# A retrieval layer's expert rows gathered by rank: first ranks 1 to 8, then 9 to 16

## Chip, cores and metric

The kernel runs on the 8 cores of one Trainium2 chip. Times are device microseconds of the slowest core, from one launch. 256 tokens of width 1024 pass through two transformer blocks, and each core ends with 32 tokens of its own.

## The reference, as far as it matters here

The last part of the second block is a PEER layer. For each token there are 8 heads. Each head makes two queries, scores them against two sets of 128 sub-keys, takes the 16 best of each set, adds them to 16 x 16 candidates, and takes the 16 best of those. Every winner names one of 16384 experts.

```
s = jnp.einsum('chpk,pnk->chpn', q, sub_keys)
sv, si = lax.top_k(s, K)                                  # K = 16
cand = sv[:, :, 0, :, None] + sv[:, :, 1, None, :]
cand_id = si[:, :, 0, :, None] * PEER_NKEYS + si[:, :, 1, None, :]
top_v, top_pos = lax.top_k(cand, K)                       # of 256
eid = jnp.take_along_axis(cand_id, top_pos, axis=-1)
gate = jax.nn.softmax(top_v, axis=-1)
act = jax.nn.gelu(jnp.einsum('cd,chkd->chk', xc, expert_u[eid]))
y = jnp.einsum('chk,chkd->cd', gate * act, expert_v[eid])
```

An expert is a row u (1024 float32) and a row v (1024 float32). A core needs 32 tokens x 8 heads x 16 ranks = 4096 experts of 8 KB.

## The kernel before, in words

Everything up to the queries of this layer is the same in both kernels and is not described.

**Stages and gathers.** The 128 partitions hold 4 heads x 32 tokens, so the 8 heads are two stages. A search finds 16 experts for each partition. A gather is one indirect DMA of GpSimd (L2324), which fetches 128 experts, one a partition: 4 heads x 2 tokens x 16 ranks. A stage has 16 gathers (FETCHES), both have 32, numbered i. The table in memory has u and v of an expert side by side, so that a row of a gather is 8 KB, and the tile `experts[b]` is 128 x 2 x 1024, 1 MB. There are 7 such buffers; gather i goes to buffer i % 7 and waits until sum i - 7 has been made (`expert_used`), and the first gather of each stage waits for that stage's indices (`experts_known`).

**The search** (`find_experts`, L2169) runs on VectorE. It waits until TensorE has scored the keys of a stage (banks 0 and 1 hold the scores of stages 0 and 1). `top16` finds the 16 best of a row in two rounds: MAX8 gives the eight largest, FIND_INDEX8 their places, MATCH_REPLACE8 lowers them in a copy, and MAX8 and FIND_INDEX8 work on the copy. It is done on both score rows, and once more on the 256 sums (`cand`). The winner's place is split into two numbers of 4 bits; these are turned into key numbers by comparing with an iota (L2188), multiplying with the keys (L2191) and adding up (L2193), each over 2 x 16 x 16 elements; keys give the expert (L2195). `turn_of`, a mask by token parity, and a 32 x 32 transpose bring the indices of a gather into one column (L2199 to L2205).

**The gates.** `lower_best` and `find_gates` make the softmax, with the exponentials on ScalarE (`gate_exps`), and put the gates into `gate_t` by the same mask and transpose.

**One gather's use.** TensorE multiplies a 0/1 matrix `spread` with the tokens h2 (`spread_tokens`, L1165), so that each of the 128 partitions has its token's row in two PSUM banks: banks 2 and 3 for even i, 0 and 1 for odd. VectorE multiplies that with u and adds up (`find_dots`, L2165). ScalarE makes gelu and multiplies with the gate into `weigh` (L1602, L1604). TensorE multiplies `weigh` with v, in four quarters, and adds all gathers up in bank 4 (`sum_experts`, L1178).

**The order of the programs.** It is written out by hand for each engine. VectorE: search 0, `lower_best`, the rest of `h2_both` (L2225, two halves), gates 0, search 1 with the dots of gather 0 in its middle, gates 1, then dots 1 to 31. TensorE: spread 0, 12 filler products (`keep_busy`), sum 0, 12 more, wait for the indices of both stages, spread 1 and 2, and then in turn sum i and spread i + 2. ScalarE loads the gelu table, weighs gather 0, loads exp and gelu again for the gates of stage 1, and weighs the rest. GpSimd has nothing but the gathers left: it filled `weigh` and the four parts of `spread` (L2314) some 55 us before.

**The end.** After sum 31 VectorE multiplies with a gain and adds the residual (L2238, L2240), a norm follows, and SyncE stores 128 KB.

Of the kernel before, what the change touches and what calls it, by code (L numbers as in the profile page):

```python
# [9 lines left out]
P = 128  # L10
T = 256
TT = T // P
D = 1024
# [24 lines left out]
TOKENS_HERE = P // (HEADS_HERE * TOPK)  # L38
FETCHES = OWN // TOKENS_HERE
# [186 lines left out]
def build(nc, x_d, kept_d, tiles_d, experts_d, cols_d, const_d, const1_d, att_d, gate_w_d, f1_d, f23_d, f4_d,  # L226
# [63 lines left out]
    with ExitStack() as rest:  # L290
# [23 lines left out]
        spread = sb("spread", [FETCHES, HEADS_HERE, TOKENS_HERE, TOPK], rest, F32R)  # L314
# [16 lines left out]
        by_turn, expert_t = sb("by_turn", [TOKENS_HERE, TOPK], rest), sb("expert_t", [OWN], rest)  # L331
        expert_i = sb("expert_i", [STAGES, FETCHES], rest, U32)
        gate_t = sb("gate_t", [STAGES, OWN], rest)
# [170 lines left out]
    def spread_bank(i):  # L504
        return 0 if i % 2 else 2
# [23 lines left out]
    def tensor_program():  # L529
# [635 lines left out]
        def spread_tokens(i):  # L1165
            if i >= 2:
                nc.tensor.wait_ge(dotted, i - 1)
            for part in range(2):
                to_slots = spread[0:2 * OWN, i % FETCHES, :, :, :].rearrange("p a b c -> p (a b c)")
                step = mm(banks[spread_bank(i) + part][:, :], to_slots, h2_both[0:2 * OWN, half(part)], start=True, stop=True)  # L1170
# [4 lines left out]
        def sum_experts(i):  # L1175
            nc.tensor.wait_ge(weighed, i + 1)
            for q in range(QUARTERS):
# [17 lines left out]

    def scalar_program():
# [399 lines left out]
        def weigh_experts(i):  # L1596
            stage, pair = i // FETCHES, i % FETCHES
            if pair == 0:
                nc.scalar.wait_ge(gates_turned, stage + 1)
            at, tokens = slice(i, i + 1), slice(pair * TOKENS_HERE, (pair + 1) * TOKENS_HERE)  # L1600
# [3 lines left out]
            act(weigh[:, i, tokens], gate_t[:, stage, tokens], ACT.Copy, scale=gelus[:, at]).then_inc(weighed, 1)  # L1604
# [3 lines left out]
        weigh_experts(0)  # L1608
# [3 lines left out]
        for i in range(1, STAGES * FETCHES):  # L1612
# [5 lines left out]
    def vector_program():  # L1618
# [519 lines left out]
        def top16(n, src, rest, values, indices):  # L2138
            for r in range(n):
                step = nc.vector.max(values(r, 0), src(r))  # L2140
            step.then_inc(vector_chain, 1)
            nc.vector.wait_ge(vector_chain, chain())
            for r in range(n):
                nc.vector.max_index(indices(r, 0), values(r, 0), src(r))
                step = nc.vector.match_replace(rest(r), values(r, 0), src(r), LOWEST)
            step.then_inc(vector_chain, 1)
            nc.vector.wait_ge(vector_chain, chain())
            for r in range(n):
                step = nc.vector.max(values(r, 1), rest(r))
            step.then_inc(vector_chain, 1)  # L2150
            nc.vector.wait_ge(vector_chain, chain())
            for r in range(n):
                step = nc.vector.max_index(indices(r, 1), values(r, 1), rest(r))
            step.then_inc(vector_chain, 1)
            nc.vector.wait_ge(vector_chain, chain())

        def eight(a):
            return lambda r, n: a[:, r, 8 * n:8 * n + 8]

# [9 lines left out]
        def find_experts(stage):  # L2169
            nc.vector.wait_ge(keys_scored, 2 * stage + 2)  # L2170
            top16(2, lambda r: banks[stage][:, chunk(2 + r)], lambda r: left[:, r, :], eight(top_v), eight(top_i))
            square_of = [P, TOPK, TOPK]
            tt(cand[:, 0, :].rearrange("p (a b) -> p a b", a=TOPK), top_v[:, 0, :].unsqueeze(2).to_broadcast(square_of),
# [353 lines left out]
```

## Time and profile before

| | us |
|---|---|
| median of 3 runs (lowest, highest) | 569.41 (568.99, 569.55) |
| the profiled execution | 569.44 |
| its span, core 3, the slowest | 567.9 |
| spans of cores 0, 1, 2 | 566.5, 560.1, 565.2 |
| spans of cores 4, 5, 6, 7 | 567.6, 563.1, 567.4, 563.5 |
| busy, TensorE | 508.6 (90%) |
| busy, VectorE | 395.9 (70%) |
| busy, ScalarE | 290.1 (51%) |
| busy, GpSimd | 105.6 (19%) |
| queue of GpSimd's DMAs | 38.36 MB, 20.0% of 16 engines' span |

The table is read from the profile of core 3. Busy shares are means over the whole span, and the part that changes is its last fifth, from about 445 us on. Each core's times count from its own first instruction, so the same event stands at different times on two cores.

### The profile page before, as it was taken

Reading aid. Unit: us, or ns where it says so; the run is one execution under the profiler, and the core shown is the slowest. Engines: PE = TensorE matmul, PEld = TensorE weight load, DVE = VectorE, ACT = ScalarE, POOL = GpSimd, SP = SyncE. Lnnn points to the kernel's source line nnn. Section 1 sums busy time; section 2 is a strip of 40 time slices with the busy share of each in tenths; the row PEclk is TensorE's granted clock in tenths of the full one; section 3 lists DMA queues with packets and bytes.
Section 4 is the critical chain, followed back from the end, with each engine's and each line's share of the span. In section 5 each row is a group of like instructions: output and inputs, shape, how many; then the busy total and the mean of one; then the engine's idle time right before and its main releaser. Section 6 shows DMA issues by size and latency. Waiting matters only on the chain.

```text
span 567.9 us, 9060 instructions; the slowest of 8 cores (560.1 to 567.9 us)
## 1 busy us (share of the span) xinstructions
PE 508.6 (90%) x3393; PEld 395.2 (70%) x3393; DVE 395.9 (70%) x748; ACT 290.1 (51%) x689; POOL 105.6 (19%) x118
## 2 busy tenths in 40 slices
PE   4997999999999989999999999999999777676774
PEld 3876776666789979999999998978776562222221
DVE  3887998746996688989888888568861675443433
ACT  4748343594653559989996454454452123111112
POOL 1100110300500213434330010022200052332300
PEclk9999899999999999999999999999999976555555
DMA  8867956352310899989989999852899479999993
GB/s 219 286 216 237 305 169 187 114 178 83 100 50 1 233 333 304 316 279 326 318 289 332 318 317 338 257 184 59 295 338 335 165 224 330 338 347 338 342 342 116
DMA packets 33659, 139.95 MB, mean 246 GB/s; under 512 B 3845, under 2 KB 4112, under 8 KB 29392
## 3 DMA queue, kind: packets, MB, share of 16 engines
q1 hardware_dynamic: 27648, 100.66, 55.0%
q0 software_dynamic: 5680, 38.36, 20.0%
q8 instruction: 27, 0.44, 0.4%
q10 hardware_dynamic: 288, 0.36, 0.3%
q14 instruction: 16, 0.13, 0.1%
HBM read 139.24 MB, written 0.13 MB: 245 GB/s over the span
## 4 chain that ended last, share of the span: by engine, by line
PE 62%; DMA 16%; DVE 13%; ACT 4%; issue 3%; POOL 1%; SPq 0%; DVEq 0%; ACTq 0%
PE psum L577 19%; DMA experts<-in_experts,expert_i 14%; PE psum L576 9%; PE psum L533 6%; PE psum L535 6%; PE psum L534 6%; DVE w_lo L1626 2%; DMA mixT<-in_x 2%; PE psum L683 2%; PE psum L1063 1%; PE psum L1178 1%; PE psum L690 1%; PE psum L1054 1%; PE psum L1101 1%; ACT w_hi L1209 1%
## 5 line engine op out<-in xcount | busy, mean ns | idle before, releaser
L1626 DVE TENSOR_TENSOR w_lo<-ring,w_hi 128x512 fp32r<-128x512 f32 x94 | 67.8, 761 | 22.7 <-ACT w_hi L1209 22.1
L533 PE MATMUL psum<-h,w_hi 128*128 128x256 f32 (+1 forms) x256 | 77.2, 302 | 4.4 <-DVE w_lo L1626 3.8
L577 PE MATMUL psum<-ff,w_hi 128*128 128x440 f32 x256 | 80.0, 373 | 0.0
L577 PE MATMUL psum<-h,w_hi 128*128 128x440 f32 x256 | 79.3, 372 | 0.0
L2165 DVE CUSTOM_DVE_ANT_0 experts<-experts,psum 128x1024 f32<-128x1024 f32 x32 | 39.0, 1221 | 54.5 <-DMA experts<-in_experts,expert_i 52.1
L534 PE MATMUL psum<-h,w_hi 128*128 128x256 f32 (+1 forms) x256 | 72.7, 284 | 0.0
L535 PE MATMUL psum<-h,w_lo 128*128 128x256 f32 (+1 forms) x256 | 72.5, 283 | 0.0
L576 PE MATMUL psum<-ff,w_lo 128*128 128x220 f32 x248 | 66.3, 267 | 0.0
L1626 DVE TENSOR_TENSOR w_lo<-ahead,w_hi 128x512 fp32r<-128x512 f32 x78 | 52.8, 712 | 17.3 <-ACT w_hi L1209 15.8
L1209 ACT CAST w_hi<-ring 128x512 fp32r<-128x512 f32 x96 | 55.4, 617 | 10.6 <-PE psum L535 6.2
L576 PE MATMUL psum<-h,w_lo 128*128 128x220 f32 x224 | 60.1, 268 | 0.1
L533 PEld LDWEIGHTS psum<-h,w_hi 128*128 128x128 f32 x256 | 50.0, 195 | 11.8 <-issue 9.1
L1178 PE MATMUL psum<-experts,weigh 128*32 128x256 f32 x256 | 33.7, 619 | 27.1 <-ACT weigh L1604 25.4
L534 PEld LDWEIGHTS psum<-h,w_hi 128*128 128x128 f32 x256 | 50.2, 196 | 1.5 <-issue 1.4
L2324 POOL DMA_INDIRECT experts<-in_experts,expert_i x32 | 30.2, 944 | 111.0 <-PE psum L1178 55.3
L535 PEld LDWEIGHTS psum<-h,w_lo 128*128 128x128 f32 x256 | 50.1, 196 | 0.0
L577 PEld LDWEIGHTS psum<-ff,w_hi 128*128 128x128 f32 x256 | 47.6, 188 | 2.9
L1209 ACT CAST w_hi<-ahead 128x512 fp32r<-128x512 f32 x78 | 45.2, 623 | 8.3 <-PE psum L577 7.5
L576 PEld LDWEIGHTS psum<-ff,w_lo 128*128 128x128 f32 x248 | 47.4, 191 | 1.4 <-DVE w_lo L1626 0.6
L577 PEld LDWEIGHTS psum<-h,w_hi 128*128 128x128 f32 x256 | 46.1, 188 | 3.0 <-issue 0.8
L1602 ACT ACTIVATE gelus<-dots 128x1 f32<-128x1 f32 x32 | 6.5, 203 | 80.5 <-DVE dots L2165 80.5
L2300 POOL TENSOR_TENSOR ff<-square,ff 128x220 fp32r<-128x220 f32 x32 | 33.0, 1031 | 61.9 <-ACT ff L1459 61.9
(402 smaller groups left out, 997.6 us busy)
## 6 DMA issues: line engine op xcount, KB each, us to landing
ring<-in_tiles SPq DMA_DIRECT2D x73, 512.0 KB, 6.7
ahead<-in_tiles SPq DMA_DIRECT2D x68, 512.0 KB, 7.5
more_ring<-in_tiles SPq DMA_DIRECT2D x47, 512.0 KB, 7.3
const<-in_const POOLq DMA_DIRECT2D x1, 1592.0 KB, 11.7
mixT<-in_x SPq DMA_DIRECT2D x2, 512.0 KB, 8.5
const<-in_const POOLq DMA_DIRECT2D x2, 512.0 KB, 7.3
xT<-in_x_kept SPq DMA_DIRECT2D x1, 880.0 KB, 6.5
f<-in_filt_w POOLq DMA_DIRECT2D x1, 512.0 KB, 5.1
```

The source lines that it names most:

```text
L533: mm(out, weight[0], moving[0], start=start, stop=False, skip_group_check=skip)
L534: mm(out, weight[0], moving[1], start=False, stop=False, skip_group_check=skip)
L535: return mm(out, weight[1], moving[0], start=False, stop=stop, skip_group_check=skip)
L576: mm(banks[bank][:, KEPT_COLS], w[1], both[:, 0, :], start=False, stop=False)
L577: step = mm(banks[bank][:, 0:2 * KEPT], w[0], both, start=begin, stop=last and c == DC - 1)
L683: step = mm(bank, matrix[:, t, :], ks[:, o, t, :], start=t == 0, stop=t == TT - 1)
L1178: step = mm(banks[4][quarter_rows(q), 0:QUARTER], weigh[:, i, :], experts[i % BUFFERS][:, 1, quarter(q)], start=i == 0, stop=i == STAGES * ...
L1209: nc.scalar.copy(w_hi[:, turn(j) % 2, half(n)], tile_of(j)[:, half(n)]).then_inc(tile_rounded, 1)
L1626: tt(w_lo[:, turn(j) % 2, half(n)], tile_of(j)[:, half(n)], w_hi[:, turn(j) % 2, half(n)], ALU.subtract).then_inc(rest_by_vector, 1)
L2165: nc.vector.tensor_tensor_reduce(in_rows, in_rows, psum[:, HALF * spread_bank(i):HALF * (spread_bank(i) + 2)], 1.0, 0.0, ALU.mult, ALU.add ...
L2300: tt(ff_lo[:, n, :], square[:, n % RING, KEPT_COLS], ff_hi[:, n, :], ALU.subtract).then_inc(ff_rest, 1)
L2324: nc.gpsimd.indirect_dma_start(experts[b][:, :, :].rearrange("p a n -> p (a n)"), None, experts_d, bass.IndirectOffsetOnAxis(expert_i[:, s ...
```

## The change

A gather is now 4 heads x 4 tokens x 8 ranks. Gathers 0 to 7 of a stage bring ranks 1 to 8 of its 32 tokens (8 turns of 4 tokens), gathers 8 to 15 bring ranks 9 to 16; a stage still has 16 gathers of 128 rows, and seven buffers stay.

The search is cut in two. `first_experts` takes the best eight of each score row, adds them to 8 x 8 candidates, takes the eight best, and hands over eight indices a partition. `more_experts` then does what is left: the second rounds on the scores, all 256 candidates, the first eight lowered in a copy, the next eight, and their indices. Both end in `choose_experts`, whose passes over 2 x 8 x 8 and 2 x 8 x 16 elements take the place of those over 2 x 16 x 16, and which has one more addition, as four tokens share a gather. `experts_known` and `gates_turned` count four times instead of two.

VectorE's order becomes: first half of search 0, the rest of `h2_both`, second half of search 0, gates 0, dots 0 and 1, first half of search 1, dots 2 and 3, second half of search 1 with dots 4 and 5 in it, gates 1, dots 6 to 31. The tokens of odd gathers are spread into banks 6 and 7 instead of 0 and 1, which hold scores. TensorE spreads gathers 0 and 1, makes 12 filler products in place of 24, and goes into its loop. ScalarE weighs six gathers before it turns to the gates of stage 1.

The last gather is fetched by two DMAs, u and then v, each 128 rows of 4 KB; its dots wait for the first, and TensorE waits for the second (`late_loaded`).

The diff, without the lines removed from the search, which stand in the listing above:

```diff
@@ -35,8 +35,10 @@
-TOKENS_HERE = P // (HEADS_HERE * TOPK)
-FETCHES = OWN // TOKENS_HERE
+RANKS = TOPK // 2
+TOKENS_HERE = P // (HEADS_HERE * RANKS)
+TURNS = OWN // TOKENS_HERE
+FETCHES = 2 * TURNS
...
@@ -311,7 +313,8 @@
-        spread = sb("spread", [FETCHES, HEADS_HERE, TOKENS_HERE, TOPK], rest, F32R)
+        spread = sb("spread", [TURNS, HEADS_HERE, TOKENS_HERE, RANKS], rest, F32R)
+        sb("spread_end", [TURNS * P - 2 * OWN], rest)
...
@@ -502,7 +505,7 @@
-        return 0 if i % 2 else 2
+        return 6 if i % 2 else 2
...
@@ -1174,20 +1177,17 @@
         nc.tensor.wait_ge(peer_x_rest, 2)
         def sum_experts(i):
             nc.tensor.wait_ge(weighed, i + 1)
+            if i == STAGES * FETCHES - 1:
+                nc.tensor.wait_ge(late_loaded, 48)
             for q in range(QUARTERS):
                 step = mm(banks[4][quarter_rows(q), 0:QUARTER], weigh[:, i, :], experts[i % BUFFERS][:, 1, quarter(q)],
                           start=i == 0, stop=i == STAGES * FETCHES - 1)
             step.then_inc(expert_used, 1)
         spread_tokens(0)
-        keep_busy(6, 12)
-        sum_experts(0)
-        keep_busy(6, 12)
-
-        nc.tensor.wait_ge(experts_known, STAGES)
         spread_tokens(1)
-        spread_tokens(2)
-        for i in range(1, STAGES * FETCHES):
+        keep_busy(5, 12)
+        for i in range(STAGES * FETCHES):
             sum_experts(i)
             if i + 2 < STAGES * FETCHES:
                 spread_tokens(i + 2)
@@ -1594,22 +1594,23 @@
         gate_exps(0)
         def weigh_experts(i):
-            stage, pair = i // FETCHES, i % FETCHES
-            if pair == 0:
-                nc.scalar.wait_ge(gates_turned, stage + 1)
-            at, tokens = slice(i, i + 1), slice(pair * TOKENS_HERE, (pair + 1) * TOKENS_HERE)
+            stage, ranks, turn_here = i // FETCHES, i // TURNS % 2, i % TURNS
+            if turn_here == 0:
+                nc.scalar.wait_ge(gates_turned, i // TURNS + 1)
+            at, tokens = slice(i, i + 1), slice(turn_here * TOKENS_HERE, (turn_here + 1) * TOKENS_HERE)
             nc.scalar.wait_ge(dotted, i + 1)
             act(gelus[:, at], dots[:, at], ACT.Gelu).then_inc(scalar_chain, 1)
             nc.scalar.wait_ge(scalar_chain, chain())
-            act(weigh[:, i, tokens], gate_t[:, stage, tokens], ACT.Copy, scale=gelus[:, at]).then_inc(weighed, 1)
+            act(weigh[:, i, tokens], gate_t[:, stage, ranks, tokens], ACT.Copy, scale=gelus[:, at]).then_inc(weighed, 1)
         load_table(ACT.Gelu)
         nc.scalar.wait_ge(masks_ready, 1 + HEADS_HERE)
-        weigh_experts(0)
+        for i in range(6):
+            weigh_experts(i)
         load_table(ACT.Exp)
         gate_exps(1)
         load_table(ACT.Gelu)
-        for i in range(1, STAGES * FETCHES):
+        for i in range(6, STAGES * FETCHES):
             weigh_experts(i)
         load_table(ACT.Sqrt)
         square_rows(1, z_rows, x_rows)
@@ -2166,44 +2145,72 @@
...
+        def ranks_of(part):
+            return slice(part * RANKS, (part + 1) * RANKS)
+
+        def chained(step):
+
+        def choose_experts(stage, part, bits):
+            wide, of = 2**bits, ranks_of(part)
+            nc.vector.tensor_single_scalar(pos_i[:, 0, of], best_i[:, 0, of], bits, ALU.logical_shift_right)
+            chained(nc.vector.tensor_single_scalar(pos_i[:, 1, of], best_i[:, 0, of], wide - 1, ALU.bitwise_and))
+            chained(nc.vector.tensor_copy(pos_f[:, :, of], pos_i[:, :, of]))
+            squares_of = [P, 2, RANKS, wide]
+            here = pairs[:, :, :, :].rearrange("p a b c -> p (a b c)")[:, 0:2 * RANKS * wide].rearrange("p (a b c) -> p a b c", a=2, b=RANKS)
+            chained(tt(here, pos_f[:, :, of].unsqueeze(3).to_broadcast(squares_of),
+                       iota[:, 0:wide].unsqueeze(1).unsqueeze(1).to_broadcast(squares_of), ALU.is_equal))
+            chained(tt(here, here, key_f[:, :, 0:wide].unsqueeze(2).to_broadcast(squares_of), ALU.mult))
+            chained(nc.vector.tensor_reduce(chosen[:, :, of], here, AX.X, ALU.add))
+            chained(stt(expert_f[:, of], chosen[:, 0, of], float(NKEYS), chosen[:, 1, of], ALU.mult, ALU.add))
+            turns_of = [P, TOKENS_HERE, RANKS]
+            chained(tt(by_turn[:, :, :], expert_f[:, of].unsqueeze(1).to_broadcast(turns_of), turn_of.unsqueeze(2).to_broadcast(turns_of),
+                       ALU.mult))
+            chained(nc.vector.transpose(expert_t[:, :], by_turn[:, :, :].rearrange("p a k -> p (a k)")))
+            chained(tt(of_turn[:, :, 0:2], of_turn[:, :, 0:2], of_turn[:, :, 2:4], ALU.add))
+            tt(expert_i[:, stage, part * TURNS:(part + 1) * TURNS], of_turn[:, :, 0], of_turn[:, :, 1], ALU.add).then_inc(experts_known, 1)
+
+        def first_experts(stage):
+            nc.vector.wait_ge(keys_scored, 2 * stage + 2)
+            of = ranks_of(0)
+            few = left[:, 0, 0:RANKS * RANKS]
+            nc.vector.max(top_v[:, 0, of], banks[stage][:, chunk(2)])
+            chained(nc.vector.max(top_v[:, 1, of], banks[stage][:, chunk(3)]))
+            for r in range(2):
+                nc.vector.max_index(top_i[:, r, of], top_v[:, r, of], banks[stage][:, chunk(2 + r)])
+            square_of = [P, RANKS, RANKS]
+            chained(tt(few.rearrange("p (a b) -> p a b", a=RANKS), top_v[:, 0, of].unsqueeze(2).to_broadcast(square_of),
+                       top_v[:, 1, of].unsqueeze(1).to_broadcast(square_of), ALU.add))
+            nc.vector.tensor_copy(key_f[:, :, of], top_i[:, :, of])
+            chained(nc.vector.max(best2[:, 0, of], few))
+            chained(nc.vector.max_index(best_i[:, 0, of], best2[:, 0, of], few))
+            choose_experts(stage, 0, 3)
+
+        def more_experts(stage):
+            of = ranks_of(1)
+            for r in range(2):
+                step = nc.vector.match_replace(left[:, r, :], top_v[:, r, ranks_of(0)], banks[stage][:, chunk(2 + r)], LOWEST)
+            chained(step)
+            for r in range(2):
+                step = nc.vector.max(top_v[:, r, of], left[:, r, :])
+            chained(step)
+            square_of = [P, TOPK, TOPK]
+            for r in range(2):
+                nc.vector.max_index(top_i[:, r, of], top_v[:, r, of], left[:, r, :])
+            chained(tt(cand[:, 0, :].rearrange("p (a b) -> p a b", a=TOPK), top_v[:, 0, :].unsqueeze(2).to_broadcast(square_of),
+                       top_v[:, 1, :].unsqueeze(1).to_broadcast(square_of), ALU.add))
+            if stage:
+                find_dots(4)
+            nc.vector.tensor_copy(key_f[:, :, of], top_i[:, :, of])
+            all_left = left[:, :, :].rearrange("p a n -> p (a n)")
+            chained(nc.vector.match_replace(all_left, best2[:, 0, ranks_of(0)], cand[:, 0, :], LOWEST))
+            chained(nc.vector.max(best2[:, 0, of], all_left))
+            chained(nc.vector.max_index(best_i[:, 0, of], best2[:, 0, of], all_left))
+            if stage:
+                find_dots(5)
+            choose_experts(stage, 1, 4)
...
@@ -2212,24 +2219,32 @@
             nc.vector.wait_ge(att_exp, PARITIES + 1 + stage)
             nc.vector.reciprocal(zsum[:, :], zsum[:, :]).then_inc(vector_chain, 1)
             nc.vector.wait_ge(vector_chain, chain())
-            turns_of = [P, TOKENS_HERE, TOPK]
-            stt(by_turn[:, :, :], best2[:, :, :].to_broadcast(turns_of), zsum[:, 0:1], turn_of.unsqueeze(2).to_broadcast(turns_of),
-                ALU.mult, ALU.mult).then_inc(vector_chain, 1)
-            nc.vector.wait_ge(vector_chain, chain())
-            nc.vector.transpose(gate_t[:, stage, :], by_turn[:, :, :].rearrange("p a k -> p (a k)")).then_inc(gates_turned, 1)
-
-        find_experts(0)
-        lower_best(0)
+            turns_of = [P, TOKENS_HERE, RANKS]
+            for part in range(2):
+                if part:
+                    nc.vector.wait_ge(gates_turned, 2 * stage + 1)
+                chained(stt(by_turn[:, :, :], best2[:, 0, ranks_of(part)].unsqueeze(1).to_broadcast(turns_of), zsum[:, 0:1],
+                            turn_of.unsqueeze(2).to_broadcast(turns_of), ALU.mult, ALU.mult))
+                nc.vector.transpose(gate_t[:, stage, part, :], by_turn[:, :, :].rearrange("p a k -> p (a k)")).then_inc(gates_turned, 1)
+
+        first_experts(0)
         for n in range(2):
             nc.vector.wait_ge(peer_x_rounded, n + 1)
             tt(h2_both[quarter_rows(1), half(n)], banks[2 + n][quarter_rows(1), :], h2_both[quarter_rows(1), half(n)],
                ALU.subtract).then_inc(peer_x_rest, 1)
+        more_experts(0)
+        lower_best(0)
         find_gates(0)
-        find_experts(1)
+        find_dots(0)
+        find_dots(1)
+        first_experts(1)
+        find_dots(2)
+        find_dots(3)
+        more_experts(1)
         lower_best(1)
         find_gates(1)
-        for i in range(1, STAGES * FETCHES):
+        for i in range(6, STAGES * FETCHES):
             find_dots(i)
@@ -2312,17 +2327,23 @@
...
         for i in range(STAGES * FETCHES):
-            b, stage, pair = i % BUFFERS, i // FETCHES, i % FETCHES
-            if pair == 0:
-                nc.gpsimd.wait_ge(experts_known, stage + 1)
+            b, stage, here = i % BUFFERS, i // FETCHES, i % FETCHES
+            if here % TURNS == 0:
+                nc.gpsimd.wait_ge(experts_known, i // TURNS + 1)
             if i >= BUFFERS:
                 nc.gpsimd.wait_ge(expert_used, i - BUFFERS + 1)
-            nc.gpsimd.indirect_dma_start(experts[b][:, :, :].rearrange("p a n -> p (a n)"), None, experts_d,
-                                         bass.IndirectOffsetOnAxis(expert_i[:, stage, pair:pair + 1], 0)).then_inc(expert_loaded[b], 16)
+            rows_here = bass.IndirectOffsetOnAxis(expert_i[:, stage, here:here + 1], 0)
+            if i < STAGES * FETCHES - 1:
+                nc.gpsimd.indirect_dma_start(experts[b][:, :, :].rearrange("p a n -> p (a n)"), None, experts_d,
+                                             rows_here).then_inc(expert_loaded[b], 16)
+                continue
+            for n in range(2):
+                nc.gpsimd.indirect_dma_start(experts[b][:, n, :], None, experts_d[:, :], rows_here,
+                                             element_offset=n * D).then_inc(late_loaded if n else expert_loaded[b], 16)
     with ctx:
         tensor_program()
```

## Rows read from the trace of the kernel before

**Rows 1.** Page, chain that ended last, share of the span by engine.
```profile
PE 62%; DMA 16%; DVE 13%; ACT 4%; issue 3%; POOL 1%; SPq 0%; DVEq 0%; ACTq 0%
```

**Rows 2.** The chain in order of time: start us, us, what.
```profile
445.57 0.51 DVE top_v L2140 x2
...
446.10 0.36 DVE top_i L2144 x2
...
447.29 0.50 DVE top_v L2149 x2
...
447.81 0.64 DVE top_i L2153 x3
...
448.47 0.43 DVE cand L2173
...
449.96 0.41 DVE left L2145
...
451.39 0.26 DVE pos_i L2182 x2
...
455.20 7.40 DMA experts<-in_experts,expert_i
...
462.73 1.22 DVE experts L2165
...
471.08 0.17 DVE experts L2165
```

**Rows 3.** Windows of core 3: busy us of each engine, clock, DMA share, GB/s.
```profile
448.00:458.00 10.00, 4.92 (x69) 3.25 (x62) 9.32 (x35) 2.64 (x7) 2.26 (x3) 0.92 0.01 3
458.00:470.00 12.00, 8.59 (x57) 7.69 (x56) 9.14 (x34) 1.98 (x4) 5.48 (x6) 0.78 0.98 303
470.00:480.00 10.00, 8.28 (x43) 2.95 (x43) 5.91 (x12) 3.88 (x12) 2.81 (x3) 0.67 0.98 333
480.00:500.00 20.00, 14.73 (x70) 4.83 (x70) 8.06 (x14) 3.49 (x14) 6.55 (x7) 0.50 0.99 341
500.00:558.00 58.00, 42.20 (x190) 13.16 (x186) 22.62 (x37) 8.97 (x36) 13.12 (x14) 0.50 0.98 340
558.00:559.00 1.00, 0.00 (x0) 0.00 (x0) 0.74 (x2) 0.20 (x1) 0.00 (x0) 0.50 0.22 90
```

**Rows 4.** Timeline, gathers' dots and last sum: start us, us, engine line.
```profile
479.45 1.22 DVE L2165 CUSTOM_DVE_ANT_0 experts<-experts,psum 128x1024 f32<-128x1024 f32 x1 [1.22 <-DMA experts<-in_experts,expert_i]
...
557.51 1.22 DVE L2165 CUSTOM_DVE_ANT_0 experts<-experts,psum 128x1024 f32<-128x1024 f32 x1 [2.70 <-DMA experts<-in_experts,expert_i]
...
559.99 1.22 DVE L2165 CUSTOM_DVE_ANT_0 experts<-experts,psum 128x1024 f32<-128x1024 f32 x1 [1.25 <-DMA experts<-in_experts,expert_i]
...
561.83 1.08 PE L1178 MATMUL psum<-experts,weigh 128*32 128x256 f32 x8 [1.40 <-ACT weigh L1604]
```

**Rows 5.** Timeline, GpSimd's issues of gathers.
```profile
461.47 0.94 POOL L2324 DMA_INDIRECT experts<-in_experts,expert_i  x1 [0.27 <-issue]
...
473.85 0.94 POOL L2324 DMA_INDIRECT experts<-in_experts,expert_i  x1 [7.22 <-PE psum L1178]
```

**Rows 6.** Groups by shape, VectorE, 445 to 472: count, busy us, mean ns.
```profile
L2188 DVE TENSOR_TENSOR pairs<-pos_f,const 128x512 f32<-128x512 f32 x2 | 1.4, 692 | 0.1
...
L2140 DVE MAX8 top_v<-psum 128x8 f32<-128x128 f32 x4 | 1.0, 290 | 0.8 <-PE psum L1138 0.8
...
L2173 DVE TENSOR_TENSOR cand<-top_v 128x256 f32<-128x256 f32 x2 | 0.8, 425 | 0.1
L2140 DVE MAX8 best<-cand 128x8 f32<-128x256 f32 x2 | 0.8, 420 | 0.0
...
L2199 DVE TENSOR_TENSOR by_turn<-expert_f,const 128x32 f32<-128x32 f32 x2 | 0.4, 192 | 0.1
```

**Rows 7.** Windows of core 1.
```profile
460.00:462.00 2.00, 1.71 (x16) 1.51 (x14) 1.86 (x6) 0.00 (x0) 0.94 (x1) 1.00 1.03 426
...
464.00:466.00 2.00, 0.66 (x3) 0.18 (x1) 1.93 (x6) 1.60 (x3) 0.00 (x0) 0.68 0.96 291
```

More of the change, by code:

```diff
@@ L330, in build @@
         expert_f = sb("expert_f", [TOPK], rest)
-        by_turn, expert_t = sb("by_turn", [TOKENS_HERE, TOPK], rest), sb("expert_t", [OWN], rest)
+        by_turn, expert_t = sb("by_turn", [TOKENS_HERE, RANKS], rest), sb("expert_t", [OWN], rest)
         expert_i = sb("expert_i", [STAGES, FETCHES], rest, U32)
-        gate_t = sb("gate_t", [STAGES, OWN], rest)
+        gate_t = sb("gate_t", [STAGES, 2, OWN], rest)
         dots, gelus = sb("dots", [OWN], rest), sb("gelus", [OWN], rest)
@@ L1168, in spread_tokens @@
             for part in range(2):
-                to_slots = spread[0:2 * OWN, i % FETCHES, :, :, :].rearrange("p a b c -> p (a b c)")
+                to_slots = spread[0:2 * OWN, i % TURNS, :, :, :].rearrange("p a b c -> p (a b c)")
                 step = mm(banks[spread_bank(i) + part][:, :], to_slots, h2_both[0:2 * OWN, half(part)], start=True, stop=True)
@@ L2136, in vector_program @@
         copy_queries(1)
[L2138 to L2141, printed above, removed]
-            nc.vector.wait_ge(vector_chain, chain())
[L2143 to L2158, printed above, removed]
         def find_dots(i):
@@ L2166, in find_dots @@
                                            ALU.mult, ALU.add, dots[:, i:i + 1]).then_inc(dotted, 1)
[L2169 to L2173, printed above, removed]
-               top_v[:, 1, :].unsqueeze(1).to_broadcast(square_of), ALU.add).then_inc(vector_chain, 1)
-            nc.vector.wait_ge(vector_chain, chain())
-            if stage:
-                find_dots(0)
-            nc.vector.tensor_copy(key_f[:, :, :], top_i[:, :, :]).then_inc(vector_chain, 1)
-            chain()
-            top16(1, lambda r: cand[:, r, :], lambda r: left[:, :, :].rearrange("p a n -> p (a n)"), eight(best2), eight(best_i))
-            for c, (op, n) in enumerate(((ALU.logical_shift_right, 4), (ALU.bitwise_and, TOPK - 1))):
-                step = nc.vector.tensor_single_scalar(pos_i[:, c, :], best_i[:, 0, :], n, op)
+        def ranks_of(part):
+            return slice(part * RANKS, (part + 1) * RANKS)
@@ L2196, in find_experts @@
-            nc.vector.wait_ge(vector_chain, chain())
-            turns_of = [P, TOKENS_HERE, TOPK]
-            tt(by_turn[:, :, :], expert_f[:, :].unsqueeze(1).to_broadcast(turns_of), turn_of.unsqueeze(2).to_broadcast(turns_of),
-               ALU.mult).then_inc(vector_chain, 1)
-            nc.vector.wait_ge(vector_chain, chain())
-            nc.vector.transpose(expert_t[:, :], by_turn[:, :, :].rearrange("p a k -> p (a k)")).then_inc(vector_chain, 1)
-            nc.vector.wait_ge(vector_chain, chain())
```

16 lines of the change are left out of this document (1 added, 15 removed).

## The prediction

> **What bounds the kernel now.** I read four views in this order. First the page's chain that ended last: it gives 16% of the span to transfers, though TensorE has 62% [rows 1]. Next the same chain in order of time, which says where that share begins. VectorE starts the first search at 445.57 us, GpSimd issues the first gather at 455.20, and from there the chain is gathers, with short pieces of dots, gelu and sums between them [rows 2]. Third, the windows: from 448 to 458 the DMA engines are idle (share 0.01), and from 458 to 558 they are busy at 0.98 or 0.99 in every stretch, at 303, then 333, then 340 GB/s [rows 3]. So the last 100 us are one stream of 32 gathers of 128 rows x 8 KB, 1.049 MB each and 33.6 MB in all. The engines that use it are not late: VectorE idles before each of the last dots and is released by a landing, and GpSimd idles until a buffer is free [rows 4, 5]. The end of this kernel is therefore the start of the stream, plus its bytes over its rate, plus a tail of 1.84 us from the start of the last dots (559.99) to the last sum on TensorE (561.83) [rows 4], and what follows that sum, which is not touched.
>
> TensorE's granted clock is at 0.50, the lower level, from 480 on [rows 3]; its last sum is in the same place at the same level afterwards, so no term for it.
>
> **The change, part by part.**
>
> *1. The first search is shortened before its first gather.* Today 9.63 us lie between its first instruction and the first issue [rows 2]. Only ranks 1 to 8 are wanted now, and an element of rank up to 8 lies in the 8 x 8 corner of candidates. What leaves the path, by start-to-start times [rows 2] and durations [rows 6]:
> - Both MATCH_REPLACE on the scores: index and replace take 446.10 to 447.29, 1.19; two indexes alone take 0.66 (447.81 to 448.47). Gain 0.53.
> - Second MAX8 pair and second index pair: 447.29 to 447.81 and to 448.47. Gain 1.18.
> - Candidates 256 to 64 elements, MAX8 and index over 64 instead of 256. TENSOR_TENSOR costs 192 ns at 32 elements, 425 at 256, 692 at 512, that is 1.04 ns an element; MAX8 rises by 130 ns from 128 to 256, the same slope, and I take it for FIND_INDEX8 too. Each of the three loses 0.20. Gain 0.60.
> - On the candidates the replace, second MAX8 and second index, 449.96 to 451.39. Gain 1.43.
> - Three passes over 2 x 16 x 16 become 2 x 8 x 8, 512 to 128 elements: 0.40 each. Gain 1.20.
> - One 16-element addition more, for four tokens a gather instead of two: 0.19 as the 32-element row, 0.21 with its wait. Loss 0.21.
>
> Sum 0.53 + 1.18 + 0.60 + 1.43 + 1.20 - 0.21 = 4.7 us. No row shows a 64-element MAX8 or a 128-element product. If they cost as much as the next size shown (128 and 256), 0.3 to 0.5 goes, so 4.3; if the small ones cost as the 32-element row, 0.2 more, so 4.9. I take the slope, because three sizes of one operation lie on it. The scores for which the search waits are not touched: it starts at 445.57. First issue then 450.5. At that time the weight stream has ended (share 0.01 from 448 to 458) [rows 3], and GpSimd's queue holds nothing ahead of the gathers that isn't long done, its smaller masks among it, so nothing is in their way.
>
> *2. What the stream does with an earlier start.* The first data moved 2.7 us after the issue (share 0.01 until 458) and the first landing was 7.40 us after it [rows 2, 3]. The stream's length is its bytes over its rate, so everything to the last landing moves by 4.7, provided that it does not run dry.
>
> *3. Does it run dry?* This is where the change could lose, since VectorE has more on its plate: the rest of h2, the second half of search 0, the gates, dots 0 and 1, the first half of search 1, dots 2 and 3, its second half with dots 4 and 5, the gates, and then dots 6. Costs: the second half of a search is the moved pieces, with 256 for 512 elements in the three passes, 6.7 us; its first half 4.6; dots 1.22 [rows 2, 4]; a gate stage about 1.6 with ACT's exp, an estimate from the same part of the chain, where search 1's last step and the gates end at 471.08. With h2 at 450.2 to 451.5 I get indices of ranks 9 to 16 at 458.2 (gather 8, the first that needs them, waits for a buffer until after 460), dots 0 at 460, search 1 from about 463.3, dots 2 and 3 to 471, then dots 4 waits for its landing: in the trace that dot starts at 479.45 on a landing [rows 4], so 474.7 now. Dots 5 ends at 479, the gates at 483.5, dots 6 ends at 484.8, and its buffer goes back at about 487 for gather 13. By then, by the rates of rows 3 moved 4.7 earlier, 12 us x 303 + 10 x 333 + 12 x 341 GB/s = 11.1 MB or 10.5 gathers have gone, of 13 issued. The cover is 2.5 gathers, 7.7 us at 3.07 each. Today's thinnest point is GpSimd's issue of gather 8 at 473.85 [rows 5], with 4.7 gathers gone of 8 (12 x 303 + 3.85 x 333), and the share stayed at 0.98 [rows 3]. Cost taken: 0. Bounds: 0 and 1.5 us, if the quickest of the 16 queues empties while the mean still holds 2.5. Queued behind the waits of dots 1 and 4 is the search itself, and behind that only indices of gathers 16 and 24, not wanted before 490. ACT's loads of the gelu and exp tables are the same three as now, and lie in the same covered stretch.
>
> *4. Spread tokens in banks 2, 3, 6, 7.* TensorE no longer waits for search 1 with tokens 1; nobody on the path asks for it. Twelve fillers go. Price 0.
>
> *5. Last gather as u and v.* The last two dots start 2.48 us apart, each on a landing [rows 4]: a gather lands that fast when its queue does nothing else, and 1.049 MB in 2.48 us is 423 GB/s, about the most that a core shows (426, core 1) [rows 7]. The u half so lands 1.24 us before v. Dots, gelu and weigh (1.84) start on u; v frees TensorE at about 0.1 after its landing, u's path at 1.84 - 1.24 = 0.60. Gain 1.24. Bounds: 0 if both land together, 1.5 at the mean pitch of 2.98 ((559.99 - 479.45) / 27). GpSimd's second issue, 0.94 + 0.27, comes some 17 us before its data's turn.
>
> The Trainium skill has a rule against this part: "DMA: Bandwidth & Descriptors", section "Anatomy of one DMA", gives each transfer from GpSimd a fixed 2.0 us beside its bytes, for the completion. Were that paid twice in a row, v would land 2.0 us after today's landing, and the last sum start 0.3 later instead of 1.2 earlier (an estimate from that page). The trace does have such a completion: the data of the last gather is nearly over by 559 (share 0.22 in the last window), and the landing comes at 559.99 [rows 3, 4]. But it has several gathers in flight, with a share of 0.98 and landings down to 2.48 apart, so completions run beside the next data.
>
> **Sum.** The profiled execution took 569.44 us, its span 567.9 and 1.5 around it; the median of the three runs is 569.41, the same within 0.03. 569.44 - 4.7 - 1.24 = **563.5 us**. Cores 0, 4 and 6 have spans within 1.5 us of core 3's (table above) and go through the same code, so the slowest core moves too.
>
> **Rivals.**
> - *Tail worth nothing, 0.11:* the completion, 1 to 1.7 us after the last data, is paid again in a row and v lands that much later, which eats the half. 569.44 - 4.7 = 564.7.
> - *Slower memory while VectorE searches, 0.14:* core 3 gets 303 GB/s in 458 to 470, when it searches, and 341 later [rows 3]. Search and dots now run beside the gathers from 453 to 484, 18 us more; at 303 instead of 341 they lose 2.0 us. 565.5. The Trainium skill has a lock that would do this, "SBUF — State Buffer", section "Who interferes with whom": VectorE's two-port copies keep GpSimd from writing descriptors. Against it: core 1 moves 426 GB/s in 460 to 462 with VectorE busy 1.86 of 2.00 us, and 291 in 464 to 466, as busy [rows 7].
> - *The early start is not passed on, 0.07:* something else than its start sets the stream's end, for instance the pair's memory, which gives a core 426 GB/s alone and about 300 to 340 when both gather. Only the tail is gained: 568.2 at best, 569.4 with none. Against it: every core starts earlier by the same amount. Half of this is within 0.2%.
> - *The ring of seven runs dry behind search 1, slower, 0.05:* the place is the release of buffers 4 to 6, which now waits for dots 4 to 6 in and after the search. It decides from where gather 13 is issued 7.7 us (cover) + 5.9 us (all gains) later than my 487, that is at 501. Dots 1 and 4 would have to wait some 14 us more for landings than reckoned; then 571 or so. Landings seen are at most 8.4 us apart where bounded (462.73 to 471.08, dots 0 and 1) [rows 2], which costs 4 us more than I reckoned between them, inside the cover.
>
> **Numbers.** Forecast 0.63, at 563.5. A difference of 0.2%, 1.1 us, is about what a measurement can tell from none. Faster by more: 0.63 + 0.11 + 0.14 + half of 0.07, 0.91; same 0.04; slower 0.05. Range: best, 4.9 and 1.5 with a first landing a little sooner, 562.3; the other end takes in the slower memory and some emptying of queues, 566.0.
>
> **What would show it.** GpSimd's first gather at 450.5 (450.3 to 450.9). Dots 0 at about 460. DMA share 0.9 or more in every window from 454 to the end of the stream; a window below 0.8 between 475 and 490 is the ring running dry. Last dots about 6 us earlier than 559.99, still 1.84 ahead of the last sum, but that sum only about 0.6 after v's landing. Wrong if the first issue is early and the last landing is not, or if landings in the second half are over 3.07 us apart.

## The result, and the profile after

The changed kernel takes 563.40 us (median; 563.37 to 563.41, and 563.06 in one more run), against 569.41 before: a ratio of 0.9894 with a 95% interval of 0.9875 to 0.9914. Here and below, executions in which the cores of one die or of both take some per cent longer at a lower granted clock are left out of times and ratios (621.62 us in one run of this kernel, 596.57 in one of the kernel before). Its profiled execution took 563.37 us, the span of the slowest core, 7, is 562.1, and the others have 557.5 to 561.6.

The page's chain that ended last, share of the span by engine, answers to [rows 1]:

```profile
PE 62%; DMA 17%; DVE 12%; ACT 4%; issue 3%; POOL 2%; SPq 0%; DVEq 0%; ACTq 0%; POOLq 0%
```

Nothing in it has changed its kind: the end is still a stream of gathers, a little sooner. The same chain in order of time (start us, us, what), core 7 of after, against [rows 2]:

```profile
446.05 0.30 DVE top_v L2179
...
450.84 1.04 POOL experts L2341
...
452.15 9.91 DMA experts<-in_experts,expert_i
...
462.08 1.22 DVE experts L2144
```

The search starts at 446.05 and the first gather is issued at 450.84, 4.79 us later; it was 9.63. The search starts 0.48 later by this core's own clock. The windows of core 7 show the stream (window; its length; busy us and count of PE, PEld, DVE, ACT, POOL; granted clock; DMA share; GB/s), against [rows 3]:

```profile
452.00:456.00 4.00, 3.69 (x29) 3.03 (x30) 3.75 (x19) 0.26 (x1) 3.04 (x4) 1.00 0.47 139
456.00:466.00 10.00, 4.69 (x28) 2.15 (x27) 8.38 (x34) 2.89 (x8) 3.57 (x4) 0.72 1.00 315
466.00:476.00 10.00, 6.94 (x32) 2.10 (x30) 9.33 (x31) 1.50 (x6) 3.33 (x4) 0.50 1.00 324
476.00:490.00 14.00, 9.10 (x41) 2.80 (x40) 8.93 (x27) 5.87 (x16) 4.16 (x5) 0.50 1.00 328
490.00:554.00 64.00, 46.80 (x210) 14.71 (x210) 25.74 (x42) 10.01 (x40) 15.92 (x17) 0.50 0.99 343
```

The share is 0.99 or 1.00 from 456 to the end, also from 476 to 490, where it would have fallen had the ring of seven buffers run dry. VectorE is busy 9.33 of 10 us from 466 to 476 and the engines that move data don't notice. The rate rises from 315 to 343 GB/s, as it rose from 303 to 341 before.

The timeline of core 7 (start us, us, engine, line, operation; in brackets the idle time before it and what ended it): two operations of the shorter search, then the end, which answers to [rows 4].

```profile
447.46 0.22 DVE L2187 MAX8 best<-left 128x8 f32<-128x64 f32 x1
448.53 0.29 DVE L2162 TENSOR_TENSOR pairs<-pos_f,const 128x128 f32<-128x128 f32 x1
...
552.84 1.22 DVE L2144 CUSTOM_DVE_ANT_0 experts<-experts,psum 128x1024 f32<-128x1024 f32 x1 [1.65 <-DMA experts<-in_experts,expert_i]
554.18 1.22 DVE L2144 CUSTOM_DVE_ANT_0 experts<-experts,psum 128x1024 f32<-128x1024 f32 x1
556.03 1.08 PE L1183 MATMUL psum<-experts,weigh 128*32 128x256 f32 x8 [0.26 <-ACT weigh L1604]
```

The sizes that no row of before had cost 0.22 (MAX8 over 64) and 0.29 us (a product of 128 elements). At the end, dots 30 wait for a landing, dots 31 only for dots 30: the u half is there already. The last sum waits for its weights and not for v. From dots 30 to the last sum it is now 3.19 us; before it was 4.32 (557.51 to 561.83).

So the slowest core's span, 567.9 before and 562.1 now, is made up as follows (core 3 before, core 7 after, by each core's clock): start of the search +0.48, search to first issue -4.84, first issue to dots 30 -0.31 (102.31 to 102.00), dots 30 to last sum -1.13, after it 0 (6.07 both). Sum -5.80.

### The profile page after: what moved, and what is told of

Same layout as the page of the kernel before. It is cut to its first block, busy times and chain, and to the rows that moved or that the text cites. A ratio compares the mean times of both kernels' runs of the same rounds, so it can differ in the third digit from the quotient of the medians.

```text
span 562.1 us, 9050 instructions; the slowest of 8 cores (557.5 to 562.1 us)
## 1 busy us (share of the span) xinstructions
PE 503.6 (90%) x3369; PEld 390.2 (69%) x3369; DVE 398.5 (71%) x780; ACT 290.2 (52%) x689; POOL 105.2 (19%) x119
## 4 chain that ended last, share of the span: by engine, by line
PE 62%; DMA 17%; DVE 12%; ACT 4%; issue 3%; POOL 2%; SPq 0%; DVEq 0%; ACTq 0%; POOLq 0%
PE psum L580 19%; DMA experts<-in_experts,expert_i 14%; PE psum L579 9%; PE psum L536 6%; PE psum L538 6%; PE psum L537 6%; DMA ring<-in_tiles 2%; DVE w_lo L1627 2%; PE psum L686 2%; PE psum L1066 1%; PE psum L693 1%; DVE experts L2144 1%; PE psum L1057 1%; PE psum L1183 1%; PE psum L1104 1%
```

## The experiments

The theory: the gain is the shorter way to the first issue (4.8 us), passed on whole by a stream whose length stays the same, and the split tail (about 1.2); the new order of dots costs nothing and only keeps the ring from running dry. The rivals: the tail is worth nothing; memory is slower beside the search; something else than the start sets the end. Ratios are to the kernel before on the same chip.

**1. The last gather whole** (e1_last_whole), on the changed kernel:

```diff
-            if i == STAGES * FETCHES - 1:
-                nc.tensor.wait_ge(late_loaded, 48)
...
-            if i < STAGES * FETCHES - 1:
+            if i < STAGES * FETCHES:
```

> The changed kernel with its last gather in one DMA again. My theory (the half brings the last dots forward by 1.24 us): 1.2 us slower than the changed kernel, 564.6; the last dots wait for a landing about 1.25 us after the dots ahead, and from the start of dots 30 to the last sum it is 4.3 us, as before, instead of 3.1. Rival, tail worth nothing: 563.4, no difference.

564.18 us, ratio 0.9906 (0.9893 to 0.992); dots 30 to the last sum are back at 4.46 us in the mean of the cores, from 3.55. The part is worth 0.8 us by the times, but the interval overlaps that of the change, so the times of this run alone don't tell it from nothing.

**2. Only the split of the last gather**, on the kernel before (e2_split_only):

```diff
+            if i == STAGES * FETCHES - 1:
+                nc.tensor.wait_ge(late_loaded, 48)
...
+            for n in range(2):
+                nc.gpsimd.indirect_dma_start(experts[b][:, n, :], None, experts_d[:, :], rows_here,
+                                             element_offset=n * D).then_inc(late_loaded if n else expert_loaded[b], 16)
```

> The kernel before with nothing changed but the last gather as u and v. My theory: 569.4 - 1.2 = 568.2, ratio 0.998. Rival, tail worth nothing (a second completion in a row): 569.4. First issue stays where it was, at 455.

567.95 us, ratio 0.9974 (0.9963 to 0.9985): 1.5 us, with 0.8 from the profiles (dots 30 to last sum 3.56 instead of 4.40 in the mean). This interval leaves out 1, so "worth nothing" falls; with the run above, the tail is worth 0.8 to 1.5 us. The end of its core 1 in the timeline:

```profile
559.06 1.08 PE L1180 MATMUL psum<-experts,weigh 128*32 128x256 f32 x8 [1.08 <-ACT weigh L1606]
560.30 1.08 PE L1180 MATMUL psum<-experts,weigh 128*32 128x256 f32 x8 [0.16 <-ACT weigh L1606]
```

The last two sums are 1.24 us apart, the length of one dots, and the last is released by its weights: here too the v half isn't what it waits for.

**3. The search as long as before** (e3_start_late): everything of the change, but 19 more MAX8 of 64 elements ahead of the first issue.

```diff
+            if stage == 0:
+                for _ in range(19):
+                    chained(nc.vector.max(best2[:, 0, of], few))
```

> The changed kernel with 19 more MAX8 over the 64 candidates of search 0, one after the other, which leave the values as they are: 19 x 0.26 = 4.9 us ahead of the first gather, about what the shortened search saved. My theory (the end is the start of the stream plus its length): 563.4 + 4.9 = 568.3, first issue to dots 30 still 102.3 us. Rival, the early start is not passed on: 563.4 to 565, with the stream shorter by what the start is later.

567.66 us, ratio 0.9968 (0.9958 to 0.9978). Search to first issue is 9.77 us. First issue to dots 30 is 102.23 to 102.39 in the three cores that end last, as before and after; core 7, the slowest, has in its timeline:

```profile
456.14 1.04 POOL L2344 DMA_INDIRECT experts<-in_experts,expert_i  x1 [55.84 <-DVE expert_i L2173]
...
558.45 1.22 DVE L2144 CUSTOM_DVE_ANT_0 experts<-experts,psum 128x1024 f32<-128x1024 f32 x1 [2.17 <-DMA experts<-in_experts,expert_i]
```

In the mean of the eight cores the same stretch is 101.1 us before, 101.2 after and 101.0 here. The time comes back nearly one for one (4.98 us later, 4.3 us lost), so the start does set the end, and "the early start is not passed on" falls. What is left against the kernel before, 1.8 us by the ratio, agrees within the intervals with the tail alone (1.5 in the run above).

**4. No dots in the second search** (e4_no_dots_in_search): all dots after it.

```diff
-        find_dots(0)
-        find_dots(1)
...
-        find_dots(2)
-        find_dots(3)
...
-        for i in range(6, STAGES * FETCHES):
+        for i in range(STAGES * FETCHES):
```

> The changed kernel with all dots after the second search, so that no buffer comes back until about 475.5. Seven gathers, 7.3 MB, last until 453.2 + 12 us x 303 GB/s + 11 x 333 = 476 as a mean, and the quickest queue (2.48 us a gather) until 470.6. My theory: the stream runs dry for 2 to 5 us, DMA share well below 0.9 between 470 and 480, time 566.5 (565.4 to 568.5). Rival, the dots in the search buy nothing because the ring's cover is long enough: 563.4.

567.38 us, ratio 0.9958 (0.9943 to 0.9973). Windows of core 4:

```profile
472.00:474.00 2.00, 0.32 (x4) 0.20 (x8) 2.00 (x3) 0.61 (x3) 0.00 (x0) 0.50 1.02 426
474.00:476.00 2.00, 2.00 (x14) 0.66 (x10) 0.14 (x2) 0.50 (x2) 0.94 (x1) 0.50 0.40 168
476.00:478.00 2.00, 2.00 (x11) 0.54 (x7) 1.23 (x2) 0.50 (x2) 0.28 (x2) 0.50 0.43 115
478.00:480.00 2.00, 2.00 (x11) 0.70 (x10) 1.23 (x2) 0.49 (x2) 1.28 (x2) 0.50 0.95 307
480.00:490.00 10.00, 10.00 (x50) 3.19 (x50) 5.90 (x9) 2.01 (x9) 4.07 (x5) 0.50 1.00 289
```

The ring, that is the seven buffers, runs dry. Gather 7 is issued 25.5 us after the first one, by when the seven in flight are almost in; the share falls to 0.40 and 0.43 for 4 us. Then the rate is only 289 GB/s for 10 us, with VectorE busy 5.90 of them. So the ring's danger is real, and a search without dots costs 4.0 us. Not all of that is the hole: core 4 has a span of 563.5, and the slowest core, 1 (566.5), has also the stall of ScalarE that the last section tells of. Its dots 0 come 25.69 us after the first issue and its dots 30 at +108.46, against +22.23 and +104.86 in core 4. In cores 4 to 7, which have no stall, dots 30 come 3.5 us later than in the changed kernel (means of +104.5 and +101.0).

**5. Only dots 0 and 1 ahead** (e5_two_dots): dots 2 to 5 after the second search.

```diff
-                find_dots(4)
...
-                find_dots(5)
...
-        find_dots(2)
-        find_dots(3)
...
-        for i in range(6, STAGES * FETCHES):
+        for i in range(2, STAGES * FETCHES):
```

> The changed kernel with dots 0 and 1 ahead of the second search and dots 2 to 5 behind it. Gather 9 is issued at about 479; nine gathers last to 482 as a mean, the quickest queue until 475.5. My theory: 0 to 1.5 us lost, 564.0. Rival, a ring that needs every early release: 565 or more. Rival, the ring's cover is never touched: 563.4.

563.51 us, ratio 0.9887 (0.9869 to 0.9905): the same as the change. In core 4 gathers 7 and 8 are issued at +12.8 and +15.5 as in after, gather 9 only at +27.9 instead of +20.0, and nothing runs dry. Four of the six dots that stand in and around the second search are worth nothing.

**6. The last two gathers as u, u, v, v** (e6_uuvv):

```diff
+        for n in range(2):
+            for i in range(STAGES * FETCHES - 2, STAGES * FETCHES):
...
```

> The last two gathers as u 30, u 31, v 30, v 31. In the changed kernel the last dots wait only for the dots ahead of them, and from dots 30 to the last sum it is 3.1 us. Theory: u 31 lands a quarter of the pair's 5 us earlier, so both dots end before v 31 lands, and the last sum starts 0.1 us after that landing: 0.4 to 0.6 us faster than the changed kernel, 562.9. Rival: a longer list of DMAs costs what it gives, 563.4.

562.96 us, ratio 0.9885 (0.9866 to 0.9905): not to be told from the change.

**7. The short search in the old order** (e7_old_order): banks 0 and 2, TensorE waits for both stages' indices, and only dots 0 inside the second search.

```diff
-        return 6 if i % 2 else 2
+        return 0 if i % 2 else 2
...
+        nc.tensor.wait_ge(experts_known, 2 * STAGES)
...
-                find_dots(4)
+                find_dots(0)
```

> The split search with the old order around it: only dots 0 inside the second search, odd tokens in banks 0 and 1, TensorE waiting for all indices before tokens 1. Buffers come back at 469.5 (gather 7) and 478 (gather 8). Eight gathers last until 479 as a mean, the quickest queue until 473. My theory: about 1 us lost, 564.4 (563.4 to 566). Rival, banks and dots are worth nothing: 563.4. Rival, they are needed for most of the gain: 567 or more.

566.41 us (565.66 to 567.15), ratio 0.9942 (0.9925 to 0.9958): a miss. I expected 1 us to be lost against the change, and it is 3.0. Windows of its core 4:

```profile
476.00:478.00 2.00, 2.00 (x14) 0.70 (x10) 0.17 (x3) 0.50 (x2) 0.66 (x1) 0.50 0.86 356
478.00:480.00 2.00, 2.00 (x14) 0.70 (x10) 1.08 (x2) 0.50 (x2) 1.21 (x2) 0.50 0.06 20
480.00:482.00 2.00, 2.00 (x14) 0.55 (x9) 1.23 (x2) 0.50 (x2) 0.82 (x1) 0.50 0.90 287
482.00:492.00 10.00, 10.00 (x50) 3.35 (x50) 6.11 (x10) 2.00 (x8) 3.88 (x6) 0.50 0.99 306
492.00:500.00 8.00, 7.45 (x36) 2.30 (x39) 3.73 (x8) 2.00 (x8) 3.72 (x4) 0.50 0.98 341
```

Gather 7 goes out at +19.4, but gather 8 waits for dots 1, whose tokens could only be spread after all searches, until +28.5. The stream stops for 2 us (share 0.06), and after it starts again it runs at 306 GB/s for 10 us and only then at 341. The hole is worth about 2 us, and the slow stretch another 1.0 (an estimate, 10 us at 306 instead of 341); I had expected 1 for all of it. These 10 us come after the last search, so the search doesn't make them slow. The slowest core here is again one with ScalarE's stall (core 1, 565.8; core 4 has 563.1). In cores 4 to 7, without it, dots 30 come at +104.5 in the mean instead of +101.0, while their spans are only 1.8 us longer, as their searches start 1.5 earlier by their own clocks. How the 3.0 us divide between hole, slow stretch and stall is therefore open.

**8 to 12. Scores first, and the place of dots 0 and 1.** e9_scores_first lets TensorE make the last key scores that the first search waits for after two of the eight blocks of tokens that it turns, instead of after all eight; e8_uuvv_early has that and u, u, v, v; e12_uuvv_early_again is e8 once more, and e11_changed_again the changed kernel, on one chip. e10_dots_in_second_half puts dots 0 and 1 where dots 4 and 5 stand, and the rest after the search.

```diff
-                turn_tokens(0, HC)
...
+                turn_tokens(0, 2)
...
+                turn_tokens(2, DC).then_inc(rows_turned, 1)
```

> Both additions at once: the last two gathers as u, u, v, v and the keys of search 0 scored ahead of most of the token turning (see the next kernel). If the end is the start of the stream plus its length plus the tail, the gains add: 0.55 + 0.4, 562.4 against 563.4 for the changed kernel. Rival: one of them is not passed on, 562.9 or more.

> The changed kernel, but TensorE turns only two of the eight token blocks ahead of the key scores of search 0. The search starts 7.3 us after the copy of h2T ends up in its tile in the changed kernel; now 6.75, and the first gather 0.55 us sooner, so 562.85. The turned tokens come 0.3 us later, which nobody on the path asks for. Rival (a start this much earlier only makes ScalarE's stall longer): 563.4.

> Between the changed kernel and the one with the old order: banks 2, 3, 6, 7, dots 0 and 1 inside the second half of search 1, all others behind it. Gather 7 goes out 19.3 us after the first, gather 8 at 21.5 and gather 9 at about 29. Nine gathers last 29 us as a mean (12 us x 303, 10 x 333, the rest at 341, after 2.7 us without data). With the old order the eighth came at 28.5 with eight to last 26, and 3.0 us were lost. My theory (what counts is when each gather goes out against what is left): 0.5 to 1.5 lost, 564.4. Rival, dots anywhere behind the search's first half cost the full 3 us: 566.4.

> The changed kernel once more, beside the next one on the same chip. Ratio to the kernel before 0.989, as measured. Where ScalarE's copy of the last queries comes after the first gather's issue, it may stand for up to 10 us on some cores; the issue of gather 7 is then late and the time is not, since dots 2 to 5 follow at once.

> The version with both additions once more: 0.47 us from the search's earlier start (6.84 instead of 7.31 us after the copy of h2T) and 0.4 from the last four half gathers: 0.9 us or 0.15% below the changed kernel beside it. Rival: the tail's part is lost in longer streams, 0.5 us or less.

e8: ratio 0.9877 (0.9861 to 0.9893), 564.71 us on a chip where the kernel before takes 571.8. e12: 0.9876 (0.9859 to 0.9894), beside 0.9889 (0.9868 to 0.991) for the changed kernel there. That is 0.13% below the change on the same chip and, for e8, 0.17% below its first measurement; the intervals overlap, so it is a lean and no result. In e8 the copy of h2 is followed by the search after 6.84 us instead of 7.31, which is 0.5 us earlier. Only one run of e9 (0.987) and two of e10 (0.988 and 0.991) could be compared, so neither has an interval, and by its times e10 can't be told from the change or from the 0.5 to 1.5 us that I expected it to lose. In e10's core 4 gathers 7 and 8 go out at +19.4 and +22.5 and no window falls below 0.93: late, and still in time. In its core 7, which has ScalarE's stall, they go out at +21.6 and +25.2, and there the share falls to 0.79 (156 GB/s) from 480 to 482. The end of e8 in the timeline of core 0:

```profile
550.25 1.22 DVE L2144 CUSTOM_DVE_ANT_0 experts<-experts,psum 128x1024 f32<-128x1024 f32 x1 [1.55 <-DMA experts<-in_experts,expert_i]
552.54 1.22 DVE L2144 CUSTOM_DVE_ANT_0 experts<-experts,psum 128x1024 f32<-128x1024 f32 x1 [1.06 <-DMA experts<-in_experts,expert_i]
553.90 1.08 PE L1183 MATMUL psum<-experts,weigh 128*32 128x256 f32 x8 [2.35 <-DMA experts<-in_experts,expert_i]
555.14 1.08 PE L1183 MATMUL psum<-experts,weigh 128*32 128x256 f32 x8 [0.16 <-DMA experts<-in_experts,expert_i]
```

Sum 30 waits 2.35 us for its v, so here a landing is the limit, and the dots stand ahead of it. Sum 31 starts 0.16 us behind sum 30, which is also what lies between the two sums in e2 above, so its v had landed by then: at most about 1.3 us after the other.

## The prediction, step by step

563.5 was predicted, and 563.40 is the median. Two terms made it, and most of what I set at nothing was nothing; but in two steps the number came out while the way there was another than mine.

*Step 1, the shorter search: as reckoned.* 4.84 us instead of 4.7, inside 4.3 to 4.9. The slope between sizes carried over: 0.22 and 0.29 us for the two sizes that no row had. The first issue came at 450.84, in its window; by its own clock this core's search starts 0.48 later.

*Step 2, the stream moves whole: held.* First issue to dots 30 is 102.31 before and 102.00 after in the slowest cores, and 102.2 to 102.4 in e3, where the late start gave the time back. Cores of one profile differ by more than that (99.2 to 102.6 in after), but their means agree within 0.2.

*Step 3, the ring: the cost of 0 holds, the way there doesn't.* Dots 0 came at 460.33 as reckoned. But I had dots 4 wait for a landing until 474.7 and gather 13 issued at +36.5. In core 7 dots 4 start at 472.25 with no wait, and gather 13 is issued at +33.0 in core 4: the cover was larger than I gave it. Nor are dots 2 to 5 what provides it (e5). What matters is the issue of gathers 7 and 8. At +12.8 and +15.5 (after), and at +19.4 and +22.5 (core 4 of e10), nothing runs dry; at +25.2 for gather 8 (core 7 of e10) the share dips to 0.79 for 2 us, and at +25.5 for gather 7 (e4), or +28.5 for gather 8 (e7), it falls to 0.40 and 0.06. The rival of the dry ring was one of 571 through buffers 4 to 6; in these runs the edge lies at buffers 0 and 1, and costs 3.5 us of stream in cores without a stall.

*Step 4, banks at price 0: right as a cost.* That they cost nothing is so. But together with the earlier dots 0 and 1 they are a condition for the gain of step 1 to arrive: with the short search in the old order (e7) 3.1 us are gained instead of 6. My sum took that for granted.

*Step 5, the tail: the right size for the cores that end last, by another limit.* I took 1.24. In cores 0, 3, 4 and 7 of after dots 30 to the last sum is 3.12 to 3.19, 1.2 less; in the other four, which end earlier, 3.60 to 4.39, and the mean gain is 0.85. I had the last sum start when v lands. In the late cores u and v are both there in time, and dots 31, gelu and weights behind dots 30 set the end, so the fall of 1.2 is 2.48 (two landings) less 1.26 to 1.34 (one dots). By "DMA: Bandwidth & Descriptors", section "Anatomy of one DMA", of the Trainium skill, a second completion of 2.0 us in a row would have undone it; the trace doesn't agree, since no core's last sum is later than 4.39 after dots 30, and in e8 the sums of the two v halves, each a DMA of its own, start 1.24 us apart.

*Slower memory while VectorE searches: refuted.* I reckoned 2.0 us for it, and the stream is no longer than before (step 2). Core 7 has 315 GB/s in the first 10 us of full share and 343 later, much as before, though 18 us more of search lie beside it. And in e7 the low rate (306) is back behind a hole with the last search over. Nor does it follow each core's own start at once. Core 6 of after, which shares a die with core 7 and whose search starts 2.9 us sooner by its own clock, gets about 400 GB/s for 6 us, with VectorE busy, and falls only then:

```profile
454.00:456.00 2.00, 0.59 (x6) 0.40 (x4) 1.59 (x8) 0.17 (x1) 1.42 (x2) 1.00 1.01 422
460.00:462.00 2.00, 2.00 (x15) 0.70 (x10) 1.83 (x13) 0.32 (x2) 0.94 (x1) 0.50 1.01 283
```

That would fit a low rate from the moment at which a neighbour's stream starts too, but as each core has its own clock, the traces don't show it. The lock named in "SBUF — State Buffer", section "Who interferes with whom", of the Trainium skill did not show: GpSimd's issues took 0.94 to 1.04 us in both kernels. What makes some 10 us of the stream slow stays open.

## What to carry to other kernels

When a stream of full share ends a kernel, look for what stands between the last known fact and its first descriptor: what is cut there comes back nearly whole: here asking eight ranks first took away 4.8 us, and putting 5.0 back cost 4.3. The buffers then have to be released before the first ring is used up, and two early releases did as much here as six; a hole costs its own length and a slow stretch behind it, 10 us at 289 and 306 GB/s in e4 and e7. At the other end, split the last transfer so that the work on its first half runs beside the second, and expect no more than the limit that comes next, here the length of the dots before.

## What the runs showed that I had not expected

**ScalarE stood still for up to 8.8 us at the start of the gathers.** Its copy of the last queries waits for nothing that the profile names, long after TensorE's product is done. Core 3 of after, timeline and windows:

```profile
459.79 0.27 ACT L1587 COPY pq_rows<-psum 128x128 f32<-128x128 f32 x1 [12.41 <-remote]
463.32 1.22 DVE L2144 CUSTOM_DVE_ANT_0 experts<-experts,psum 128x1024 f32<-128x1024 f32 x1 [0.87 <-PE psum L1173]
```

```profile
452.00:456.00 4.00, 0.00 (x0) 0.00 (x0) 3.73 (x16) 0.00 (x0) 3.11 (x4) 1.00 0.91 293
456.00:466.00 10.00, 5.53 (x22) 3.96 (x23) 4.99 (x18) 3.07 (x10) 1.59 (x2) 0.51 0.99 288
466.00:476.00 10.00, 7.94 (x57) 3.89 (x55) 9.45 (x41) 1.48 (x6) 3.75 (x4) 0.84 0.98 338
476.00:490.00 14.00, 9.58 (x48) 3.00 (x48) 10.19 (x30) 5.69 (x15) 3.74 (x4) 0.50 1.00 344
```

TensorE does nothing from 452 to 456, ScalarE's copy comes at 459.79, 8.77 us after TensorE's last product for it, and dots 0 at 463.32 are 13.79 after the first issue instead of 9.5. In after, cores 0 to 3 show it (2.42, 4.03, 0.95 and 8.77 us), cores 4 to 7 don't. Over the nine profiles with an early start it is in 33 of 72 cores, and always in cores of one die; in the kernel before, e2 and e3, where the copy comes 2.7 us or more ahead of the first gather's issue, in none of 24. In after it costs nothing that shows, since the ring covers it: dots 30 come at +102.23, and every window is above 0.9. In core 1 of e7, where nothing covers it, it does:

```profile
459.50 0.27 ACT L1592 COPY pq_rows<-psum 128x128 f32<-128x128 f32 x1 [13.08 <-remote]
```

```profile
478.00:480.00 2.00, 1.66 (x10) 0.66 (x10) 0.87 (x2) 0.79 (x3) 0.00 (x0) 0.61 0.01 4
480.00:482.00 2.00, 2.00 (x11) 0.70 (x10) 1.23 (x2) 0.07 (x1) 1.11 (x2) 0.50 0.03 8
482.00:484.00 2.00, 2.00 (x11) 0.59 (x10) 1.18 (x2) 0.43 (x2) 0.78 (x2) 0.50 0.47 131
```

Dots 0 come at +20.06 instead of +16.03 in that kernel's cores 4 to 7, the hole lasts until 484, and dots 30 are at +108.16 instead of +102.46 to +106.01. Core 1 is the slowest core of e7, as the stalled core 1 is of e4. That the early gathers bring the stall about is what the counts say, and e3, which differs from the changed kernel only in its late start, has it in none of 8 cores. But they aren't enough for it: in cores 4 to 7 of after the copy also comes behind the first issue, by 0.46 to 1.29 us, and nothing stalls. By which way it comes about is open. A fetch of ScalarE's own instructions that stands behind the gathers was my guess, and no run tried it. The profile speaks rather against it: in core 3 of after the only packet of an instruction queue between 451 and 461 lies in 452.0 to 452.5 and took 0.94 us, 7 us ahead of the copy, and core 4, without a stall, has one like it from 451.0 to 451.5.
